# Opening of a hybrid decoder step: half turns between channel steps, gain row spread by matmuls, CY zeroed ahead of the bias transfer

### What does this kernel compute?

```python
def trunk_layer(h, attn_fn, conv_prev, mem_k, mem_v, lam_init, lw):
    xn = rms_norm(h, n_mix_pre)
    u = xn @ w_in                                  # 1024 -> 2560 columns
    q, k, v, ca, cg = jnp.split(u, ...)
    glu = ca * jax.nn.sigmoid(cg)
    att = rms_norm(attn_fn(q, k, v), subln_g) * (1.0 - lam_init)
    conv, conv_state = conv_branch(glu, conv_prev, dw_w, dw_b, ln_g, ln_b)
    merged = jnp.concatenate([att.reshape(B, T, ATT_WIDTH) * beta_att, conv * beta_conv], axis=-1)
    h = h + rms_norm(merged @ w_out, n_mix_post)
    h = h + rms_norm(cross_attention(rms_norm(h, n_x_pre), mem_k, mem_v, w_xq, w_xo), n_x_post)
    xf = rms_norm(h, n_ffn_pre)
    f = (jax.nn.silu(xf @ w_gate) * (xf @ w_up)) @ w_down
    return h + rms_norm(f, n_ffn_post), k, v, conv_state
```

### What does the change do?

Six things are changed. The gain row is loaded as one row (GROW) rather than spread over 128 partitions by the DMA; two matmuls with a row of ones spread it into PSUM, and ScalarE copies it to GBC. ScalarE takes one root of a constant ahead of that. TURN_ORDER is another order, and ScalarE and VectorE follow it. TensorE does eight of the turns as halves of four transposes, behind single channel steps of the first four chunks. GpSimd zeroes CY as soon as all parts of x are split, ahead of the bias transfer, and GP's head between the two bias transfers. ScalarE's bias additions wait for the small tables and for CY alone, and VectorE's taps wait for the zeroing of GP.

```diff
--- before.py
+++ after.py
@@ -162,6 +162,7 @@
         XIN = at("XIN", [P, QT, D], F32, R3)
         XSIN = at("XSIN", [TS, D], F32, R2B + 21216)
         XN = [at("XN0", [P, D], F32, RC + 2336), at("XN1", [P, D], F32, R2B + 25312)]
+        GROW = at("GROW", [1, D], F32, R2A)
         GBC = at("GBC", [P, D], F32, RC + 6656)
         XSQ = at("XSQ", [P, D], F32, R2B + 128)
 
@@ -312,6 +313,8 @@
         X_SEM = [0, 1, 2, 2, 3, 3, 4, 4]
         xs_in = sem("xs_in")
         gain_in = sem("gain_in")
+        gain_bc = sem("gain_bc")
+        gain_ok = sem("gain_ok")
         x_stat = sem("x_stat")
         x_scaled = sem("x_scaled")
         x_turned = sem("x_turned")
@@ -320,8 +323,8 @@
         raw_taken_v = sem("raw_taken_v")
         TOKENS = [(P * t, P) for t in range(QT)] + [(TP, TS)]
 
-        TURN_ORDER = [("n", 0), ("n", 1), ("r", 0), ("n", 2), ("r", 1), ("n", 3), ("r", 2), ("n", 4), ("r", 3),
-                      ("n", 5), ("r", 4), ("n", 6), ("r", 5), ("n", 7), ("r", 6), ("n", 8), ("r", 7), ("r", 8)]
+        TURN_ORDER = [("n", 0), ("n", 1), ("r", 0), ("n", 2), ("r", 1), ("n", 3), ("r", 2), ("n", 4), ("n", 5),
+                      ("r", 3), ("r", 4), ("n", 6), ("r", 5), ("n", 7), ("n", 8), ("r", 6), ("r", 7), ("r", 8)]
         TURNED = {e: 2 * i for i, e in enumerate(TURN_ORDER)}
 
         def x_rows(t):
@@ -593,7 +596,7 @@
             pool.memset(EPS, RMS_EPS).then_inc(ones_ok, 1)
             pool.memset(LEPS, LN_EPS).then_inc(ones_ok, 1)
 
-            pool.wait_ge(gain_in, 16)
+            pool.wait_ge(gain_ok, 1)
             for t in range(1, QT, 2):
                 pool.wait_ge(x_in[X_SEM[t]], 16)
                 if t >= 3:
@@ -603,15 +606,15 @@
             pool.wait_ge(raw_taken_v, QT + 1)
             pool.dma_start(hD, H[:, :, :].rearrange("p k t -> p (k t)")).then_inc(h_spilled, 16)
 
+            pool.wait_ge(in_lo, MIX_PARTS)
+            pool.memset(CY[:, :, :], 0.0).then_inc(ones_ok, 1)
             pool.wait_ge(set_v, SET_BVEC)
             pool.dma_start(bD, BVEC[:, :].unsqueeze(1).to_broadcast([NH, P, 384])).then_inc(bvec_out, 16)
+            pool.wait_ge(set_v, SET_ALL)
+            pool.memset(GP[:, :, 0:CK - 1], 0.0).then_inc(ones_ok, 1)
             pool.wait_ge(bvec_out, 16)
             pool.dma_start(BIAST[:, :, :], bass.AP(tensor=bD.tensor, offset=127,
                                                    ap=[[383, P], [384 * P, NH], [1, 256]])).then_inc(bvec_out, 16)
-
-            pool.wait_ge(set_v, SET_ALL)
-            pool.memset(GP[:, :, 0:CK - 1], 0.0).then_inc(ones_ok, 1)
-            pool.memset(CY[:, :, :], 0.0).then_inc(ones_ok, 1)
 
             kout = io["k_prompt"][0, 0].rearrange("(i p) h d -> p i h d", p=P)
             with pool.Fori(0, NH) as h:
@@ -725,9 +728,12 @@
             def copy(dst, src, **kw):
                 return act.activation(dst, src, ACT.Copy, **kw)
 
-            act.dma_start(GBC[:, :], io["norm_mix_pre"][0].unsqueeze(0).to_broadcast([P, D])).then_inc(gain_in, 16)
+            act.dma_start(GROW[:, :], io["norm_mix_pre"]).then_inc(gain_in, 16)
             act.sem_inc(psum_free, AHEAD)
             act.wait_ge(ones_ok, 3)
+            act.activation(SMALL[:, 76:77], EPS, ACT.Sqrt)
+            act.wait_ge(gain_bc, 1)
+            copy(GBC[:, :].rearrange("p (a d) -> p a d", a=2), PS[:, 0:2, :]).then_inc(gain_ok, 1)
 
             def x_root(t):
                 n = TOKENS[t][1]
@@ -753,16 +759,16 @@
 
             for t in range(2):
                 x_root(t)
-            for t in range(QT + 1):
+            for kind, t in TURN_ORDER:
+                if kind == "r":
+                    raw_half(t)
+                    continue
                 if t + 2 <= QT:
                     x_root(t + 2)
                 x_high(t)
-                if t:
-                    raw_half(t - 1)
                 if t in (1, 2):
                     act.wait_ge(raw_landed[0], 32)
                     copy(WH[t - 1][:, :, :], RAW[0][:, :, P * (t - 1):P * t]).then_inc(hi_done, 1)
-            raw_half(QT)
 
             act.wait_ge(set_v, 3)
             act.activation(LAMW[:, 2:4], LAMW[:, 0:2], ACT.Exp).then_inc(set_a, 1)
@@ -798,7 +804,8 @@
                 act.activation(tok3(ST[1][:, :]), bc3(3), ACT.Sigmoid).then_inc(psum_free, 1)
 
             glu_parts(0)
-            act.wait_ge(ones_ok, 5)
+            act.wait_ge(set_v, SET_ALL)
+            act.wait_ge(ones_ok, 4)
             for c in range(CT):
                 act.activation(CY[:, c, :], CY[:, c, :], ACT.Identity, bias=vec("dw_b", c)).then_inc(cy_ok, 1)
             with act.Fori(1, CT) as i:
@@ -1161,17 +1168,17 @@
                 dve.wait_ge(x_turned, TURNED["r", t] + 2)
                 dve.tensor_copy(H[:, 4:8, at0:at0 + n], half_bank(7, n)).then_inc(raw_taken_v, 1)
 
-            dve.wait_ge(gain_in, 16)
+            dve.wait_ge(gain_ok, 1)
             x_scale(0)
-            for t in range(QT + 1):
+            for kind, t in TURN_ORDER:
+                if kind == "r":
+                    raw_half(t)
+                    continue
                 if t < QT:
                     x_scale(t + 1)
                 x_low(t)
-                if t:
-                    raw_half(t - 1)
                 if t in (1, 2):
                     low_weights(t - 1)
-            raw_half(QT)
 
             def set_lambda():
                 dve.wait_ge(rows_in, 16 * 20)
@@ -1270,6 +1277,7 @@
                                              op0=ALU.mult, op1=ALU.add).then_inc(conv_step, 1)
 
             dve.wait_ge(cy_ok, CT)
+            dve.wait_ge(ones_ok, 5)
             dve.wait_ge(glu_done, 2 * CT)
             with dve.Fori(0, 3) as i:
                 for v in range(4):
@@ -1741,7 +1749,7 @@
 
             t0 = TILE0["in"]
 
-            def x_turn(kind, t):
+            def x_turn(kind, t, halves=(0, 1)):
                 n = TOKENS[t][1]
                 if kind == "n":
                     pe.wait_ge(x_scaled, t + 1)
@@ -1750,7 +1758,7 @@
                 else:
                     pe.wait_ge(xs_in, 16)
                 src = x_rows(t) if kind == "r" else XN[t % 2][0:n, :]
-                for a in range(2):
+                for a in halves:
                     if t:
                         if kind == "n":
                             pe.wait_ge(in_lo, 2 * (t - 1) + a + 1)
@@ -1761,7 +1769,7 @@
                                  src[:, P * (4 * a + k):P * (4 * a + k) + P])
                     x.then_inc(x_turned, 1)
 
-            def chunk_of_first(u, c):
+            def chunk_of_first(u, c, among):
                 pe.wait_ge(split_done, t0 + u + 1 + AHEAD_RAW)
                 pe.wait_ge(psum_free, t0 + u + 1)
                 arrived = 2 * min(QT + 1, (CHUNK * (c + 1) + P - 1) // P)
@@ -1773,6 +1781,8 @@
                     pe.matmul(out, WH[u][:, k, :], XH[:, k, cols], start=(k == 0), stop=False)
                     pe.matmul(out, WH[u][:, k, :], XL[:, k, cols], start=False, stop=False)
                     x = pe.matmul(out, WL[u][:, k, :], XH[:, k, cols], start=False, stop=(k == KT - 1))
+                    if k in among:
+                        x_turn(*among[k])
                 if c == 2:
                     x.then_inc(tile_done, 1)
 
@@ -1801,18 +1811,24 @@
                     x.then_inc(set_pe, 1)
 
             pe.wait_ge(ident_ok, 2)
-            for n, (kind, t) in enumerate(TURN_ORDER):
+            pe.wait_ge(gain_in, 16)
+            pe.wait_ge(ones_ok, 1)
+            for a in range(2):
+                x = pe.matmul(PS[:, a, :], ONES[0:1, :], GROW[:, 512 * a:512 * a + 512], start=True, stop=True)
+            x.then_inc(gain_bc, 1)
+            pe.wait_ge(gain_ok, 1)
+            for kind, t in TURN_ORDER[0:5]:
                 x_turn(kind, t)
-                if n == 4:
-                    chunk_of_first(0, 0)
-                if n == 6:
-                    chunk_of_first(1, 0)
-                if n == 10:
-                    chunk_of_first(0, 1)
-                if n == 12:
-                    chunk_of_first(1, 1)
+            chunk_of_first(0, 0, {1: ("n", 3, [0]), 2: ("n", 3, [1]), 5: ("r", 2, [0]), 6: ("r", 2, [1])})
+            chunk_of_first(1, 0, {0: ("n", 4, [0]), 1: ("n", 4, [1]), 5: ("n", 5, [0]), 6: ("n", 5, [1])})
+            x_turn("r", 3)
+            x_turn("r", 4)
+            chunk_of_first(0, 1, {0: ("n", 6, [0]), 1: ("n", 6, [1]), 5: ("r", 5, [0]), 6: ("r", 5, [1])})
+            chunk_of_first(1, 1, {0: ("n", 7, [0]), 1: ("n", 7, [1]), 5: ("n", 8, [0]), 6: ("n", 8, [1])})
+            for t in (6, 7, 8):
+                x_turn("r", t)
             for u in range(2):
-                chunk_of_first(u, 2)
+                chunk_of_first(u, 2, {})
             set_rows()
             tile(t0 + 2, 0, XH, XL)
             set_state()
```

### What does the profiler show before the change?

One profiled execution on the slowest core, in us unless ns is written; L12 is line 12 of the kernel. 1 busy time (PEld: TensorE's weight loads), 2 busy tenths in 40 slices (PEclk: granted clock), 3 DMA queues, 4 the chain that ended last, 5 costly groups with the idle time before them and its releaser, 6 DMA issues.

```text
span 1984.5 us, 32041 instructions
## 1 busy us (share of the span) xinstructions
PE 1809.7 (91%) x12995; PEld 1656.1 (83%) x12995; DVE 945.9 (48%) x1145; ACT 498.9 (25%) x861; POOL 117.3 (6%) x145
## 2 busy tenths in 40 slices
PE   6879998989988978898989879999999999999993
PEld 6779995656557968697779759999999999999982
DVE  5315888876765358422252393432323432333445
ACT  5111115666556221402431241110000010000122
POOL 2000001000220001001000020000000000000000
PEclk9889999999999989998999989999999999999995
DMA  5411216756785114213321121121111111111113
GB/s 177 134 44 59 69 64 204 204 166 199 247 300 188 64 46 145 107 43 127 128 86 43 42 88 43 43 63 43 42 43 42 44 63 43 43 42 37 48 44 131
DMA packets 137100, 187.80 MB, mean 95 GB/s; under 512 B 7720, under 2 KB 99050, under 8 KB 136486
## 3 DMA queue, kind: packets, MB, share of 16 engines
q1 hardware_dynamic: 122670, 121.47, 20.1%
q0 software_dynamic: 14192, 64.53, 9.2%
q10 hardware_dynamic: 144, 0.52, 0.1%
HBM read 166.17 MB, written 20.74 MB: 94 GB/s over the span
## 4 chain that ended last, share of the span: by engine, by line
PE 82%; DVE 7%; ACT 6%; issue 3%; DMA 2%; POOL 0%; SPq 0%; DVEq 0%; POOLq 0%; ACTq 0%
PE PS L1704 20%; PE PS L1705 19%; PE PS L1706 19%; PE PS L1694 7%; PE PS L1903 2%; PE PS L1925 2%; PE PS L1949 2%; DMA bias_rows<-BVEC 2%; PE PS L1824 2%; PE PS L2194 2%; ACT KTS L726 1%; PE PS L1986 1%; PE PS L1719 1%; PE PS L2215 1%; DVE Y L1225 1%
## 5 line engine op out<-in xcount | busy, mean ns | idle before, releaser
L1704 PE MATMUL PS<-XH,WH 128*128 128x352 f32 x1968 | 637.3, 324 | 18.8 <-ACT ST L726 18.8
L1705 PE MATMUL PS<-XL,WH 128*128 128x352 f32 x1968 | 632.4, 321 | 0.0
L1706 PE MATMUL PS<-XH,WL 128*128 128x352 f32 x1968 | 631.9, 321 | 0.0
L1125 DVE CAST WH<-RAW 128x1024 fp32r<-128x1024 f32 x126 | 94.2, 748 | 696.2 <-PE PS L1706 670.7
L1704 PEld LDWEIGHTS PS<-XH,WH 128*128 128x128 f32 x1968 | 370.4, 188 | 19.1 <-ACT ST L726 19.1
L1705 PEld LDWEIGHTS PS<-XL,WH 128*128 128x128 f32 x1968 | 371.1, 189 | 0.0
L1706 PEld LDWEIGHTS PS<-XH,WL 128*128 128x128 f32 x1968 | 370.2, 188 | 0.0
L1266 DVE SCALAR_TENSOR_TENSOR CY<-GP,DW,CY 128x1024 f32<-128x1024 f32 x124 | 158.5, 1278 | 1.0 <-DVE CY L1269 1.0
L1127 DVE TENSOR_TENSOR WL<-RAW,WH 128x1024 fp32r<-128x1024 f32 x126 | 156.5, 1242 | 4.3
L1704 PE MATMUL PS<-HH,WH 128*128 128x352 f32 x462 | 149.0, 323 | 0.0
L1705 PE MATMUL PS<-HL,WH 128*128 128x352 f32 x462 | 148.1, 321 | 0.0
(11 more groups left out here) (336 smaller groups left out, 2317.2 us busy)
## 6 DMA issues: line engine op xcount, KB each, us to landing
PG<-in_cache_k SPq DMA_DIRECT2D x128, 256.0 KB, 3.0
PG<-in_cache_v SPq DMA_DIRECT2D x64, 256.0 KB, 4.0
PG<-in_cache_v POOLq DMA_DIRECT2D x64, 256.0 KB, 4.2
RAW<-in_w_gate SPq DMA_DIRECT2D x22, 512.0 KB, 4.0
RAW<-in_w_up SPq DMA_DIRECT2D x22, 512.0 KB, 5.2
RAW<-in_w_in SPq DMA_DIRECT2D x20, 512.0 KB, 6.0
h_spill<-H POOLq DMA_DIRECT2D x2, 4224.0 KB, 11.9
H<-h_spill POOLq DMA_DIRECT2D x2, 4224.0 KB, 13.7
```

The lines of the kernel that those rows point to most:

```text
L1125: dve.tensor_copy(WH[v % 2][:, :, :], raw).then_inc(hi_done, 1)
L1704: pe.matmul(out, WH[u][:, k, :], xh[:, k, cols], start=(k == 0), stop=False)
L1705: pe.matmul(out, WH[u][:, k, :], xl[:, k, cols], start=False, stop=False)
L1706: mm = pe.matmul(out, WL[u][:, k, :], xh[:, k, cols], start=False, stop=(k == kt - 1))
```

### How fast was the old version?

| what | value |
|---|---|
| time, median of 3 runs | 1985.19 us (1980.44 to 1985.21) |
| the profiled execution's own time | 1986.06 us |
| its span | 1984.5 us |
| granted TensorE clock, mean over the span | 0.961 |
| busy: TensorE matmul / VectorE / ScalarE / GpSimd | 91% / 48% / 25% / 6% |
| chain that ended last: TensorE / VectorE / ScalarE / issue / DMA | 82% / 7% / 6% / 3% / 2% |

### What was predicted before the run?

The prediction took TensorE's own stream, with its three standstills, to set the end. Its terms, 21.0 + 2.5 - 0.5 + 2.5 + 0.5 = 26 us off 1985.2 us, gave 1959 us, range 1953 to 1967 us.

### What happened to the run time?

Run time went down by 1.2%.

The changed kernel takes 1960.66 us (median of 4 runs, 1957.66 to 1962.77) against 1985.2 us: 24.5 us less, a ratio of 0.988 with a 95% interval of 0.9859 to 0.9901. The span of its profiled execution is 1958.0 us, 26.5 us less than before.

What follows compares the result with a forecast made beforehand.

Steps and rivals of the forecast that it cites:

- The wait of 18.8 us and the clock behind it: Before the input projection's fifth tile: TensorE's whole 18.8 us wait goes, and 2.2 us of low clock after it: 21.0 us.
- The times of day of that step: Before the fifth tile: small tables complete at about 81 us, ScalarE's biases added by about 86, TensorE asks at 91.
- Two table loads off the path: At the start, between x's landing and the first root: the early root takes the table ahead, saving 2.5 us.
- The gain by matmul: At the start, before ScalarE's first square: spreading the gain by matmul and copy costs 0 to 1 us, taken as 0.5.
- The half turns: Around the chunks of the first two tiles: they fill TensorE's 4.1 us of waits for XL, counted as 2.5 us.
- The clock in the opening: In the 4 us after the waits for XL: the clock of 0.57 gives back at most 1.7 us, counted as 0.5.

Runs made afterwards that it cites:

- the opening alone: The changed kernel with the zeroing of CY and of GP's head put back behind the bias transfer: 1982.43 us against 1985.97 us, ratio 0.9981.

### Why was the prediction right, and where its terms were off?

The forecast was 1959 us in a range of 1953 to 1967 us, and the time is 1960.66 us against 1985.2 us. The main cause was named: TensorE stood still for 18.8 us ahead of the fifth tile of the input projection, because ScalarE, which had to free the tile's PSUM bank, was waiting for GpSimd to zero the convolution's buffer, and GpSimd had put that zeroing behind a transfer of 33 us that has nothing to do with it. With the zeroing ahead of the transfer, the wait is gone.

- **The wait of 18.8 us and the clock behind it, 21.0 us in the sum: right.** With this reordering alone, on the kernel before, the time fell from 1985.97 to 1962.84 us, and the trace from the turn of the set-up rows (behind the first two tiles) to the copy behind the fifth tile was 21.05 us shorter. With it taken out of the changed kernel the time was 1982.43 us, and TensorE waited 18.7 us again. So the reordering is nearly all of the gain.
- **The times of day of that step: right in order, each put 5 to 6.5 us too late.** The small tables were expected about 81 us, the bias additions done by 86, TensorE's demand at 91. They came at 75.1, 79.5 and about 85.8 us, so the bank, free at 80.4 us, was free with 5.4 us to spare. The demand came 5.4 us sooner than forecast: 4.0 us are the lead of the opening (58.66 instead of 62.62 us at the set-up rows), and the rest is a stretch at a low clock behind it, 1.6 us, that this trace does not have.
- **Two table loads off the path, 2.5 us, less 0.5 us for spreading the gain by matmul: too high.** The first turn (TensorE's first transposes of x) moved from 12.66 to 11.18 us, by 1.5 and not 2.0 us. The first root did come 2.0 us earlier (VectorE's reciprocal at 8.99 instead of 11.03 us). But now VectorE's first scaling met GpSimd's product and took 1.85 us instead of 1.29. With GpSimd's product held back it took 1.28 us; with the gain spread by DMA, where it met more of the product, 3.06 us. I had not looked at what an earlier VectorE would run into.
- **The gain by matmul, 0.5 us: the size was near, its effect on x was left out.** ScalarE's first square came at 7.41 us with it, and at 6.56 us with the gain spread by DMA, so it holds the square back by 0.85 us. But the 512 KB of the spread held back x: its first two blocks took about 6 us to land with the spread, and 4.1 us without. With the spread back, the first turn came at 11.55 us, 0.37 us later than with the matmuls.
- **The half turns, 2.5 us: two and a half times too much.** These are turns of x cut in halves and put between the channel steps of the first chunks. They do cut TensorE's waits for XL (VectorE's low part of x) from 4.1 to 1.5 us, which is what I counted. But the stretch of turns and chunks, less what a low clock cost in it, only fell from 48.3 to 48.5 us to 47.3 to 47.5 us: 0.9 to 1.0 us. The forecast put the loss down to small stalls of the mixed stream. The rows show busy time instead: TensorE was idle 1.9 us less than in the kernel with the reordering alone, but busy 0.9 us longer over the same number of matmuls. With whole turns in the changed kernel the median was 1962.47 us.
- **The clock in the opening, 0.5 us: not shown to be the change's to give.** The profile after shows none of the low stretches of before, 1.7 us and 1.6 us of its 26.5 us. But runs with the same half turns had one of 1.7 us from 20 to 30 us, and a run with the opening of before had none ahead of the set-up rows. The stretch at about 0.76 from 63 to 70 us stood in seven of eight traces, with either opening. So the profiled execution of the changed kernel was one of the luckier ones in this stretch. What starts these stretches was not settled.

The terms of 2.0, 2.5 and 0.5 us for the opening sum to 5.0 us. The rows bear out 1.5 + 1.0 = 2.5 us, and the timed runs of the opening alone (ratio 0.9981, 0.997 to 0.9993) say 3.8 us, between 1.4 and 6.0 us. So the total was near because more than eight tenths of it was one wait with the clock behind it, whose size could be read off a row; the small terms were 1.2 to 2.5 us too high together. That the forecast gain of 26 us is only 1.5 us above the measured one is in part luck, as the changed kernel alone varies from 1957.66 to 1962.77 us.

The Trainium skill, on the page "SBUF — State Buffer", section "Who interferes with whom", says that a VectorE instruction with two SBUF inputs contends with a GpSimd instruction that reads SBUF, and calls the port pair that they share an exclusive lock. The trace agrees: the scaling ended 1.07 and 1.08 us behind GpSimd's end whether it had started 0.78 or 1.98 us ahead of that end, and GpSimd's own 2.35 us did not change.

### What carries over to other kernels?

Look for cheap, independent work that stands in an in-order queue behind the wait for a transfer, and whose result a third engine needs: here 3.6 us of zeroing behind a 33 us transfer, two engines away from the one that stood still, were worth 21 us. Put that work ahead of the wait. When an engine is made to start earlier, look at what runs beside it at its new time. A gain of 1 to 2 us in a stretch where the clock comes and goes by 1.7 us is only to be read from marks in several traces, with the low windows taken off.

### What did the runs show of the hardware?

- VectorE's scaling with two inputs in SBUF takes 1.28 us alone, 1.85 us when it starts 0.78 us before the end of a GpSimd product that reads SBUF, and 3.06 us when it starts 1.98 us before that end. The earlier start did not bring an earlier end. GpSimd's product took 2.35 us in each case.
- With an early root of a constant there was one table load of 1.28 us, at 1.62 us and off the path, and none for the copies and squares behind it until the next at 50.66 us. Without the early root there were two on the path, one before the copy and one before the first root, and the first turn was 1.81 us later. The Trainium skill's page "ScalarE: Activation LUTs", section "Table sets: the hidden batching unit", says that cheap functions such as the copy are in every set. The trace agrees for the copy, and shows the same for the square.
- The granted clock of the same instructions differed between executions in the opening (0.57 from 53 to 57 us in one, 1.00 in another), by 1.7 us of time. After TensorE had been idle for 18.8 us the clock was 0.55 over the next 5 us, near the lower of its two levels (1.2 and 2.4 GHz), which cost 2.2 us.
- Without the 512 KB that spread the gain over the partitions, the first two blocks of x landed 4.1 to 4.3 us after their issue, in five traces, instead of 6.0 to 6.2 us in three with it.
- A chunk's matmul behind a group of transposes took 0.40 us and the next started 0.25 us after it, against 0.32 and 0.16 us further on, at a granted clock of 1.00.
- The broadcast of the bias rows to DRAM took 33 us both before and after, at a DMA share of about 0.25 in the stretch where little else moved.
